# A hybrid trunk layer on eight cores: 258 instead of 256 columns for q, zb, za and b

## The diff under test

The jobs of q, zb, za and b stream `h` from token 62 and not 64, 258 columns and not 256, as the jobs of xa and c do. Their bank then holds 258 columns, and what drains them reads columns 2 to 257 of the bank (`TC - n` is 2 for n = T = 256, and 0 for n = TC).

```diff
     def pair_banks(j, n):
-        return bank[:, JOB_BANK[j] - 1:JOB_BANK[j] + 1, 0:n]
+        return bank[:, JOB_BANK[j] - 1:JOB_BANK[j] + 1, TC - n:TC]
...
                     if kind == "v":
                         channel_jobs(SIDE_BY_SIDE[j], slice(0, TH), 2 * P)
                     else:
-                        channel_jobs(SIDE_BY_SIDE[j], slice(HALO, TH))
+                        channel_jobs(SIDE_BY_SIDE[j], slice(TH - TC, TH))
                 elif j < EARLY + 2:
                     pass
-                elif kind in ("xa", "c"):
+                elif kind in CHANNEL_MAJOR:
                     channel_job(j, slice(TH - TC, TH))
-                elif kind in CHANNEL_MAJOR:
-                    channel_job(j, slice(HALO, TH))
```

## The computation

```python
h = rms_norm(x, norm_pre)
proj = jnp.einsum('bsd,de->bse', h, w_in)
xa, b_gate, c_gate, z_a, q, k, v, z_b, g_a, g_b = jnp.split(proj, SPLIT_POINTS, axis=-1)
u_a = b_gate * causal_depthwise_conv(c_gate * xa, conv_w) * jax.nn.silu(z_a)   # 3 taps over tokens
y_a = jnp.einsum('bsc,cd->bsd', u_a, w_proj_a)
u_b = sliding_window_attention_with_sinks(q, k, v, sinks) * jax.nn.silu(z_b)
y_b = jnp.einsum('bsc,cd->bsd', u_b, w_proj_b)
merged = jax.nn.sigmoid(g_a) * y_a + jax.nn.sigmoid(g_b) * y_b
out = jnp.einsum('bsd,de->bse', merged, w_out)
x = x + rms_norm(out, norm_post)
```

## Baseline

| what | value |
|---|---|
| time, median of 3 runs | 294.35 us (294.2 to 294.8) |
| profiled execution: span of the slowest core | 292.4 us (cores 289.9 to 292.4) |
| PE busy | 281.1 us (96%), 1898 matmuls |
| PEld (weight loads) busy | 261.8 us (90%) |
| DVE busy | 189.7 us (65%) |
| ACT busy | 161.0 us (55%) |
| chain that ended last, by engine | PE 94%, DMA 3% |
| matmul clock, in tenths by 40 slices of the span | 9 (90% or more) in all but the second (5) and the last (7) |

### Profiler output for the unedited kernel

The page is one execution under the profiler, slowest core; times in us unless marked ns, Lnnn a source line. Parts: engine busy times, 40 slices in busy tenths (PEclk is TensorE's granted clock), DMA queues, the critical chain, the costliest instruction groups (busy, mean ns, idle before and its releaser), DMA issues.

```text
span 292.4 us, 5504 instructions; the slowest of 8 cores (289.9 to 292.4 us)
## 1 busy us (share of the span) xinstructions
PE 281.1 (96%) x1898; PEld 261.8 (90%) x1898; DVE 189.7 (65%) x266; ACT 161.0 (55%) x288; POOL 3.1 (1%) x12
## 2 busy tenths in 40 slices
PE   5799999999999999999999999999999999999991
PEld 5699999999999999999999988888888888888891
DVE  1573997977785669687675857565583664478242
ACT  3467966755474355558535785967553615526020
POOL 1001000000000000000000000000000000000000
PEclk9599999999999999999999999999999999999997
DMA  6999959764646526364534454364473549433021
GB/s 144 279 315 332 258 203 212 284 220 134 217 134 230 192 97 213 96 221 140 196 147 143 152 194 163 128 230 145 157 222 126 180 129 317 165 87 132 0 74 72
DMA packets 15370, 51.75 MB, mean 177 GB/s; under 512 B 1840, under 2 KB 2096, under 8 KB 15344
## 3 DMA queue, kind: packets, MB, share of 16 engines
q1 hardware_dynamic: 15200, 51.39, 54.4%
q10 hardware_dynamic: 144, 0.02, 0.1%
HBM read 50.35 MB, written 1.05 MB: 176 GB/s over the span
## 4 chain that ended last, share of the span: by engine, by line
PE 94%; DMA 3%; SPq 1%; DVE 1%; issue 0%; ACT 0%; DVEq 0%; POOLq 0%; ACTq 0%
PE bank L349 89%; DMA w_raw<-pieces 3%; PE bank L413 2%; PE bank L426 1%; PE bank L450 1%; SPq L322 0%; DVE x_rows L1009 0%; DVE w_lo L737 0%; DVEq L307 0%; ACT w_hi L547 0%; PE bank L458 0%; POOLq L307 0%; PE bank L399 0%; SPq L312 0%; PE bank L463 0%
## 5 line engine op out<-in xcount | busy, mean ns | idle before, releaser
L747 DVE TENSOR_TENSOR w_lo<-w_raw,w_hi 128x1024 fp32r<-128x1024 f32 x87 | 104.4, 1220 | 29.4 <-ACT w_hi L558 29.1
L349 PE MATMUL bank<-h_hi,w_hi 128*128 128x256 f32 (+2 forms) x400 | 115.3, 288 | 3.4 <-DVE w_lo L737 3.4
L349 PE MATMUL bank<-h_lo,w_hi 128*128 128x256 f32 (+2 forms) x400 | 114.5, 286 | 0.0
L349 PE MATMUL bank<-h_hi,w_lo 128*128 128x256 f32 (+2 forms) x400 | 114.4, 286 | 0.0
L558 ACT ACTIVATE w_hi<-w_raw 128x1024 fp32r<-128x1024 f32 x87 | 87.7, 1051 | 13.2 <-PE bank L349 10.7
L349 PEld LDWEIGHTS bank<-h_hi,w_hi 128*128 128x128 f32 x400 | 77.0, 193 | 3.9 <-issue 3.9
L349 PEld LDWEIGHTS bank<-h_hi,w_lo 128*128 128x128 f32 x400 | 77.2, 193 | 0.0
L349 PEld LDWEIGHTS bank<-h_lo,w_hi 128*128 128x128 f32 x400 | 77.1, 193 | 0.0
L349 PE MATMUL bank<-w_hi,ua_hi 128*128 128x512 f32 (+1 forms) x72 | 26.7, 370 | 0.0
L349 PE MATMUL bank<-w_hi,ua_lo 128*128 128x512 f32 (+1 forms) x72 | 26.4, 366 | 0.0
L349 PE MATMUL bank<-w_lo,ua_hi 128*128 128x512 f32 (+1 forms) x72 | 26.3, 366 | 0.0
(11 more groups left out here) (100 smaller groups left out, 284.7 us busy)
## 6 DMA issues: line engine op xcount, KB each, us to landing
w_raw<-pieces SPq DMA_DIRECT2D x87, 512.0 KB, 4.5
w_raw<-pieces SPq DMA_DIRECT2D x6, 256.0 KB, 9.2
x_rows<-x_own SPq DMA_DIRECT2D x2, 512.0 KB, 12.4
out<-x_rows SPq DMA_DIRECT2D x4, 256.0 KB, 2.3
stage<-x_turned SPq DMA_DIRECT2D x3, 320.0 KB, 8.5
gpost<-norm_post SPq DMA_DIRECT2D x1, 512.0 KB, 8.4
stage<-x_turned SPq DMA_DIRECT2D x2, 160.0 KB, 3.9
stage<-x_halo SPq DMA_DIRECT2D x1, 256.0 KB, 13.6
```

The source lines that it names most:

```text
L349: mm = nc.tensor.matmul(dst, s, v, start=first and n == 0, stop=last and n == 2)
L747: V.tensor_tensor(w_lo[:, p % RING, :], w_raw[:, p % RAW, :], f(w_hi[:, p % RING, :]), ALU.subtract).then_inc(wlo_ready, 1)
```

## Forecast, written ahead of the run

TensorE was taken to bound the kernel: 768 matmuls, each 0.90 ns quicker, give 0.69 us, cut to 0.65 us for the q jobs. Off 294.35 us that predicted 293.7 us, range 293.3 to 294.4 us.

## Timing with the edit

New time over old: 0.9975, so close to no change.

| | before | with the change |
|---|---|---|
| median of 22 runs | 295.14 us | 294.42 us |
| ratio, 95% interval | | 0.9975 (0.9963 to 0.9987) |
| span of the slowest core in the profile | 292.4 us | 293.2 us |
| TensorE's chain from the first matmul group after the norm to the last matmul, eight cores | 257.60 to 257.67 us | 257.03 to 257.18 us on seven, 258.61 us on core 5 |

The kernel became faster by 0.25% (0.13 to 0.37%), which is 0.74 us of 295.14 us (0.38 to 1.09 us). Before the change three runs had given 294.35 us; the 22 runs that stand beside those of the changed kernel, with these three among them, gave 295.14 us. One run before and two with the change fell into a slower state of the chip (310 to 312 us), and the ratio leaves these out.

The account below looks back on a forecast made before the run.

Parts of the forecast that it names:

- What bounds it: Where the change acts, TensorE bounds the kernel, 94% of the last chain; it waits for VectorE twice, in the first microseconds.
- the kernel's own rows: Chain before the change: six xa and c jobs (144 matmuls, 258 columns) 17.20 us; six za and b jobs (256) 17.33 us.
- What the forecast left open, width or start: Wide matmuls start their read at token 62, not 64; whether width or start brings 0.90 ns, the change copies both.
- The sum: 32 of 48 channel jobs, 768 matmuls of q, zb, za and b, each 0.90 ns quicker: 0.69 us.
- deductions: First q jobs beside the start-up may not give 0.09 us; score group after second q jobs may keep a few hundredths.
- the splitting of the queries: Second q jobs end at a score group whose queries must first be split, which may keep a few hundredths of the gain.
- The step that failed: Whole kernel: 0.65 us taken off a base of 294.35 us, giving 293.7 us.
- The way to a slower time: Quick pitch belongs to the xa and c stage; columns cost 0.44 ns each: 0.68 us more, 295.0 us; slower 0.07.

## Afterwards

### Why the prediction was right in the difference and wrong in the level

- **What bounds it.** The claim was that TensorE never waits where the change acts, so that a shorter distance between matmul starts goes straight to the end. It holds: its waits came to 3.4 us in two pieces before and after, and its chain from the first matmul group after the norm to the last matmul fell from 257.60 to 257.67 us on eight cores to 257.03 to 257.18 us on seven of them. The eighth, core 5, took 10.20 us for its first 72 matmuls, where the others took 8.68 to 8.75 us; its granted clock was 0.83 there, and 1.00 on the others.
- **The main cause.** The kernel is faster because the matmuls of q, zb, za and b start 119.0 ns apart in the mean instead of 120.0 ns, and TensorE waits for nothing where they run. The forecast read the gain from the kernel's own rows: 144 matmuls of 258 columns in 17.20 us against 17.33 us for 144 of 256, so 0.90 ns each. With the change the za and b stretches took 17.19 to 17.20 us, both of them on all eight cores. With 256 columns the starts stand 120 ns apart, and the change breaks this up into an uneven sequence with a mean of 119.0 ns. This is the gain that the trace shows, two columns more included. The forecast took it for granted that one form has one speed. The runs show that it can have two, and five of the shorter stretches, of 72 matmuls, ran at 120 ns with the change; that all sixteen long ones came out quick is luck as far as the forecast's rows could tell.
- **What the forecast left open, width or start.** It is neither alone. With the start moved to token 62 but 256 columns the stretch of 144 matmuls took 17.33 us; with 258 columns from token 0 it took 17.44 to 17.45 us. Reads of 258 from tokens 62 and 60 and of 260 from token 60 were quick (17.20, 17.20 and 17.15 us), whether the read ended on the last token of the row or two before it. The forecast was right to leave it open, since the change copied both.
- **The sum.** It said 768 x 0.90 ns = 0.69 us, and 0.65 us after deductions. The chain shows 0.54 us (median of the cores), without the 72 matmuls of q that come before its first piece; without them the forecast's term is 696 x 0.90 ns = 0.63 us. Part of the rest went where the forecast had put it, to the score matmuls after the second q jobs, which now begin 0.02 to 0.05 us after them and began at once before. The forecast put this down to the splitting of the queries; the profile does not show what the scores waited for. Part went where it had not looked: on four of the cores single stretches of 72 matmuls still ran at the even 120 ns (8.64 us, where the others took 8.57 us). The measured time fell by 0.74 us, with an interval of 0.38 to 1.09 us.
- **The step that failed.** "I take 0.65 us off 294.35 us": the difference was right, the level it was taken from was not. The 294.35 us were the median of three runs; 22 runs of the same kernel, these three included, gave 295.14 us, 0.79 us higher, which is more than the whole effect. So 294.42 us came out, above the 293.3 to 294.4 us that were forecast. The range had room for an error of the difference, and too little for one of the level.
- **The way to a slower time.** It was that the quick distance belongs to the stage of xa and c and that a column costs 0.44 ns, 295.0 us in all. The stage was ruled out by the change itself. Two columns more did cost something in another form: 258 from token 0 took 17.45 us for 144 matmuls of za and b against 17.33 us for 256, which is 0.83 ns for the two.

What stays open is why the form matters. The runs show a mean distance of 120.0 ns that many forms can fall into: 256 columns always from tokens 64 and 62, 258 from token 30 on seven cores in one stretch and on one in another, 258 from token 0 in the q jobs. The distances are then even, or three that repeat (such as 117, 121 and 122 ns). Outside of it each form has a mean of its own: 17.01 us a stretch of 144 for 258 from token 30, 17.14 us for 260 from 60, 17.20 us for 258 from 62 or 60, 17.45 us for 258 from 0, 17.49 us for 256 from 30. That a stretch keeps what it fell into could be a matter of phase between the stream of matmuls and something periodic; this is a guess that no run tests. The width was always changed for the read and for the write into the bank together, so no run parts these two. Weight loads fill the same stretches as completely as the matmuls do (17.20 of 17.20 us in the busy times), but their part was not tested.

### What to carry to other kernels

Where matmuls run back to back, take the distance between starts from stretches of the chain, and compare shapes that the kernel already has: durations in the groups (285 against 283 ns here) hide a gain of 0.9 ns in 120. If the starts of a shape stand exactly evenly apart, and a slightly larger or shifted one is quicker, try the neighbours on the chip, start and width together, since one alone can give nothing or a loss. And when the expected effect is 0.2%, the base is as uncertain as the effect: forecast the difference, and let the range of the time carry the spread of the base.

### What the runs showed of the hardware that was not expected

A matmul that streams more columns can be quicker: 260 columns from token 60 took 17.14 us for 144 matmuls, 258 from token 62 took 17.20 us and 256 from token 64 took 17.33 us, all at a granted clock of 1.00. The Trainium skill, page "TensorE: Matmul & The Clock Gate", section "Back-to-back issue gap", gives for an isolated matmul a gap that grows with the columns, 262 cycles for 256, which is 109 ns at 2.4 GHz. Here 256 columns took 120.0 ns, 258 from token 62 took 119.0 ns and 260 from token 60 about 118.6 ns: in this stream the distance does not always grow with the columns. The same section says that the figures for an isolated matmul do not hold for a stream of weight loads and matmuls, where both operations set the distance; no run here separates the two.

The same form in the same program can run at two speeds for a whole stretch: 258 columns from token 30 took 17.01 us or 17.34 us for 144 matmuls, on different cores at the same place and on one core in two places.
